# A two-layer transformer block on one NeuronCore: jobs of layer 0 by column range, and two modulation columns formed earlier

**Profile.** How to read it: one execution, slowest core, us unless ns; L and a number is a source line. 1 busy time by engine, 2 the same in 40 slices (tenths; PEclk the granted TensorE clock), 3 DMA queues, 4 the chain that set the end, 5 groups by cost and what they waited for, 6 DMA issues and landing times.

```text
span 1534.6 us, 21285 instructions
## 1 busy us (share of the span) xinstructions
PE 1458.8 (95%) x8124; PEld 1250.9 (82%) x8124; DVE 1026.4 (67%) x1556; ACT 537.0 (35%) x819; POOL 70.6 (5%) x107
## 2 busy tenths in 40 slices
PE   6998889999999999999999989988899999999999
PEld 3787778788878888888888878867698888888887
DVE  5578777759985666666766678776747655555555
ACT  4342565424332222222212225465525333232331
POOL 0023200000000000000000000320000000000000
PEclk9999999999999999999999999999999999999999
DMA  9632000232652433243333412300011332222234
GB/s 386 246 128 97 23 9 9 83 110 69 206 164 97 150 109 116 91 135 121 118 101 112 137 42 77 102 31 9 0 56 56 110 107 99 96 96 96 82 109 137
DMA packets 43265, 158.01 MB, mean 103 GB/s; under 512 B 5200, under 2 KB 6608, under 8 KB 42064
## 3 DMA queue, kind: packets, MB, share of 16 engines
q1 hardware_dynamic: 43216, 157.35, 30.0%
HBM read 155.23 MB, written 2.10 MB: 103 GB/s over the span
## 4 chain that ended last, share of the span: by engine, by line
PE 75%; DVE 15%; issue 4%; ACT 3%; DMA 2%; SPq 0%; POOL 0%; DVEq 0%; ACTq 0%; POOLq 0%
PE ps L599 56%; PE ps L548 6%; PE ps L550 5%; PE ps L549 5%; DVE ada_out L1198 2%; DVE w_lo L1183 2%; DVE tmp L1276 1%; DMA ada_step<-in_w_step 1%; DVE H_lo L1285 1%; DVE qkt L1463 1%; DVE prob L1510 1%; DVE ss L1265 1%; DVE pt_lo L1291 1%; PE ps L562 1%; DMA w_raw<-in_w_main 1%
## 5 line engine op out<-in xcount | busy, mean ns | idle before, releaser
L599 PE MATMUL ps<-H_hi,w_hi 128*128 128x512 f32 (+1 forms) x1280 | 388.1, 352 | 12.5 <-DVE tmp L1389 5.0
L599 PE MATMUL ps<-H_lo,w_hi 128*128 128x512 f32 (+1 forms) x1280 | 386.5, 350 | 0.0
L599 PE MATMUL ps<-H_hi,w_lo 128*128 128x512 f32 (+1 forms) x1280 | 386.2, 350 | 0.0
L896 ACT ACTIVATE w_hi<-w_raw 128x1024 fp32r<-128x1024 f32 x174 | 181.2, 1055 | 438.6 <-PE ps L599 383.3
L1298 DVE SCALAR_TENSOR_TENSOR X<-ps,mod,X 128x512 f32<-128x512 f32 (+1 forms) x296 | 180.9, 645 | 115.5 <-PE ps L599 85.0
L599 PEld LDWEIGHTS ps<-H_hi,w_hi 128*128 128x128 f32 x1280 | 214.7, 189 | 48.3 <-issue 9.8
L599 PEld LDWEIGHTS ps<-H_hi,w_lo 128*128 128x128 f32 x1280 | 214.8, 189 | 32.6
L599 PEld LDWEIGHTS ps<-H_lo,w_hi 128*128 128x128 f32 x1280 | 214.8, 189 | 31.9
L1183 DVE TENSOR_TENSOR w_lo<-w_raw,w_hi 128x1024 fp32r<-128x1024 f32 x174 | 215.6, 1249 | 33.4 <-ACT w_hi L896 30.5
L1625 DVE SCALAR_TENSOR_TENSOR tmp<-ps,vec,tmp 128x511 f32<-128x511 f32 (+1 forms) x132 | 87.3, 661 | 131.9 <-ACT tmp L1155 124.1
L599 PE MATMUL ps<-inner_hi,w_hi 128*128 128x512 f32 (+1 forms) x528 | 162.5, 357 | 2.5 <-DVE w_lo L1183 0.9
(11 more groups left out here) (180 smaller groups left out, 1999.2 us busy)
## 6 DMA issues: line engine op xcount, KB each, us to landing
w_raw<-in_w_main SPq DMA_DIRECT2D x176, 512.0 KB, 3.2
ada_raw<-in_w_ada SPq DMA_DIRECT2D x73, 512.0 KB, 4.2
ada_step<-in_w_step SPq DMA_DIRECT2D x7, 2048.0 KB, 14.1
hw_raw<-in_w_head SPq DMA_DIRECT2D x8, 320.0 KB, 3.0
X<-in_x SPq DMA_DIRECT2D x2, 1024.0 KB, 7.5
cb<-in_cvec SPq DMA_DIRECT2D x2, 1024.0 KB, 7.2
out_x<-X SPq DMA_DIRECT2D x8, 256.0 KB, 4.5
rtab<-in_rope SPq DMA_DIRECT2D x4, 384.0 KB, 7.0
```

Source lines behind the costliest of these rows:

```text
L599: ins = pe.matmul(job.ps(a, b), ww[:, wsl], xx[:, xk, a:b], start=first and n == 0, stop=last and n == 2)
L896: act.activation(w_hi[c % 4][:], w_raw[c % 2][:], ACT.Copy).then_inc(chunk_hi, 1)
```

**Starting point.**

| what | value |
|---|---|
| time, median of 3 runs (range) | 1542.56 us (1538.03 to 1544.17) |
| profiled execution: its time, its span | 1536.34 us, 1534.6 us |
| TensorE busy (PE) | 1458.8 us, 95% |
| VectorE busy (DVE) | 1026.4 us, 67% |
| ScalarE busy (ACT) | 537.0 us, 35% |
| chain that ended last, main lines | PE L599 56%, PE L548 6%, DVE L1198 2%, DVE w_lo L1183 2% |
| PE busy from 500 to 900 us (feed-forward of layer 0) | 400 of 400 us |
| PE's wait for the first latent copies, at 83.12 us | 0.56 us |
| one pass of a modulation column (L1198), mean | 1.25 us, 107 of them |
| raw weight chunk, modulation column: size | 512 KB each |
| DMA rate, 76 to 78 us and 88 to 90 us | 297 GB/s, 408 GB/s |

**Computes.**

```python
D_MODEL, SEQ, CTX_LEN, DEPTH, D_FF = 1024, 512, 256, 2, 2816
for i in range(DEPTH):
    sh1x, sc1x, g1x, sh2x, sc2x, g2x = adaln(c, ada_w[i], ada_b[i])        # silu(c) @ w + b, six parts of 1024
    sh1c, sc1c, g1c, sh2c, sc2c, g2c = adaln(c_ctx, ada_w[i], ada_b[i])
    hx = rmsnorm(x, norm1_g[i]) * (1 + sc1x) + sh1x
    hc = rmsnorm(ctx, norm1_g[i]) * (1 + sc1c) + sh1c
    (qn_x, qr_x, kn_x, kr_x, v_x), rest_x = mixer_features(hx, *feat_w, rope)   # h @ w_in: latents (448 columns),
    (qn_c, qr_c, kn_c, kr_c, v_c), rest_c = mixer_features(hc, *feat_w, None)   # pool and gates (1024 columns)
    ...
    x = x + g1x * mixer_output(attn_x, rest_x, *out_w)
    x = x + g2x * conv_ffn(rmsnorm(x, norm2_g[i]) * (1 + sc2x) + sh2x, *ffn_w)
    if i < DEPTH - 1:
        ...                                                                     # the same for ctx
def conv_ffn(h, w_up, w_conv, w_down):
    g, u = jnp.split(h @ w_up, 2, axis=-1)
    return (jax.nn.silu(dwconv3(g, w_conv)) * u) @ w_down
```

**Patch.** In the a2 jobs and in the `up` and `down` jobs of the feed-forward loop, a job of layer 0 now does all its matmuls of one column range and then all of the other: x first in even jobs, ctx first in odd ones. Layer 1 has one range in these jobs. Of the six modulation columns formed among the a2 jobs, two are formed before VectorE waits for the latents' squares; the other four follow jobs 0, 1, 2 and 4, where six followed jobs 0 to 4 and 6. The loads move with them: the first two columns are loaded ahead of weight chunks 6 to 9, and the next two after those chunks.

```diff
--- before.py
+++ after.py
@@ -326,7 +326,8 @@
     PE_SQUARES = (1, 3, 5)
     DVE_SQUARES = (0, 2, 4, 6, 7)
 
-    AFTER_A2 = (1, 1, 1, 1, 1, 0, 1, 0)
+    ADA_EARLY = 2
+    AFTER_A2 = (1, 1, 1, 0, 1, 0, 0, 0)
     IN_U0, IN_FF = ((3, 2), (2, 2)), ((2, 1), (1, 1))
 
 
@@ -390,13 +391,16 @@
                 load(4)
                 load(5)
             load_head(HEADS * L + 1)
+            if L == 0:
+                sp.wait_ge(ada_rows_done, STEPS)
+                for n in range(ADA_EARLY):
+                    load_ada(n)
             for j in range(4):
                 load(c0 + 6 + j)
             if L == 0:
-                sp.wait_ge(ada_rows_done, STEPS)
-                for n in range(2):
-                    load_ada(n)
-            n = 2
+                for n in range(ADA_EARLY):
+                    load_ada(ADA_EARLY + n)
+            n = 2 * ADA_EARLY
             for j in range(8):
                 load(c0 + 10 + j)
                 if L == 0 and AFTER_A2[j] and n < ADA_A2:
@@ -602,6 +606,10 @@
 
         def slot(c):
             return w_hi[c % 4], w_lo[c % 4]
+
+        def turn_about(sg, n):
+
+            return sg[::-1] if n % 2 else sg
 
         pe.wait_ge(consts, 6)
         pe.wait_ge(csil_done, 1)
@@ -653,8 +661,9 @@
                 job, c = Job(JOB["a2", L][j]), c0 + C_A2 + j
                 pe.wait_ge(chunk_lo, c + 1)
                 job.open(pe)
-                for kk in range(KD):
-                    last = part(job, sg, slot(c), P * kk, H, kk, kk == 0, kk == KD - 1)
+                for one in turn_about(sg, j):
+                    for kk in range(KD):
+                        last = part(job, [one], slot(c), P * kk, H, kk, kk == 0, kk == KD - 1)
                 job.filled(last)
 
             def pool_project(m):
@@ -846,8 +855,9 @@
                     job = Job(jn + n, i, 24)
                     pe.wait_ge(chunk_lo, c + n + 1 + 12 * i)
                     job.open(pe)
-                    for kk in range(KD):
-                        last = part(job, sg, slot(c + n), P * kk, H, kk, kk == 0, kk == KD - 1)
+                    for one in turn_about(sg, n):
+                        for kk in range(KD):
+                            last = part(job, [one], slot(c + n), P * kk, H, kk, kk == 0, kk == KD - 1)
                     job.filled(last)
 
             def down(jn, c, p, buf, i, per_j, per_c):
@@ -857,8 +867,9 @@
                 for m in range(KD):
                     job = Job(jn + m, i, per_j)
                     job.open(pe)
-                    for kk in range(2):
-                        last = part(job, sg, slot(c + kk), P * m, x, kk, kk == 0, kk == 1)
+                    for one in turn_about(sg, m):
+                        for kk in range(2):
+                            last = part(job, [one], slot(c + kk), P * m, x, kk, kk == 0, kk == 1)
                     job.filled(last)
 
             up_first(JOB["u0", L], c0 + C_FF)
@@ -1368,6 +1379,11 @@
                                          ALU.mult).then_inc(tab_ok[L], 1)
             dve.tensor_scalar(qg[:, 0:1], V(L, V_QN), SCALE, None, ALU.mult).then_inc(tab_ok[L], 1)
             ada = 0
+            if L == 0:
+                dve.wait_ge(cb_ok, 1)
+                for ada in range(ADA_EARLY):
+                    ada_column(ada, 0, 4 * STEPS + ada, 2)
+                ada += 1
             dve.wait_ge(lat_sq[L], LAT_SQ[L])
             for g, n in enumerate((QR, KVR, ROPE)):
                 dve.tensor_scalar(lat_ss[:, g], lat_ss[:, g], 1.0 / n, EPS, ALU.mult, ALU.add).then_inc(lat_ms[L], 1)
@@ -1422,8 +1438,6 @@
                             ins = lo_half(kvl[1][:], job.ps(0, NT), kvl[0][:], V(L, V_KVC))
                         job.last_read(ins)
                 if L == 0 and AFTER_A2[j]:
-                    if ada == 0:
-                        dve.wait_ge(cb_ok, 1)
                     ada_column(ada, 0, 4 * STEPS + ada, 2)
                     ada += 1
                     if ada == ADA_A2:
```

**Outcome.** About level: a run takes 0.34% less time than it did.

The changed kernel took 1533.29 us (median of 20 runs), the kernel before 1538.15 us (median of 20 runs, the first three among them): a ratio of 0.9966, with a 95% interval of 0.9951 to 0.9981, so 2.9 to 7.5 us faster. Ratios and their intervals come from the fast runs alone (here 19 and 18 runs; 5078.19 us of the changed kernel and 1812.77 and 2901.57 us of before are left out) and are not quotients of the medians. The first three runs of before had a median of 1542.56 us. The profiled execution after took 1533.17 us with a span of 1531.4 us.

A forecast was written before the change was run, and what follows sets the result against it. TensorE was taken to bound the kernel where the change acts. Grouping's some 2 us and 0.5 us around the input projections made about 2.5 us less: 1540 us, between 1535 and 1545 us.

The forecast's parts named there:

- one pace for the alternating order: Layer 0's a2, up and down jobs: alternating 512- and 256-column matmuls take 0.347 us a pair, against 0.345 us grouped.
- the 2 us booked: Grouping in layer 0's a2, up and down jobs: about 1.2 ns saved on each of 1632 pairs, some 2 us.
- the delay: Around the input projections: weight chunk 6, queued behind the two columns' 1 MB, lands 2.6 to 3.5 us later.
- the net at 0.5 us: Input projections: gain at the later wait, mostly given back by a longer wait at the second a2 job; 0.5 us counted.
- the shortening: TensorE's 5.03 us wait for an eviction could shrink by 2.5 to 3.7 us, as one column no longer precedes it.
- 2.5 us off the median of three runs: Whole kernel: some 2 us from grouping and 0.5 us from the columns, about 2.5 us less, giving 1540 us.

**Why the prediction missed.**

The prediction was 1540 us, between 1535 and 1545; measured were 1533.29 us against 1538.15 us, a ratio of 0.9966 (0.9951 to 0.9981). The direction was right and the change is within 0.5%, but the time is 1.7 us below the range.

**The main cause of the gain is the grouping, in a way that the prediction did not have.** With alternating widths TensorE has two paces, 0.347 and 0.353 us for a pair of one 512-column and one 256-column matmul, at full clock and never idle (579 and 568 matmuls in 100 us of the feed-forward loop). In each of three profiled executions the loop kept to one of them after its first jobs. By span times granted clock, which takes most of what the low clock cost out of a time, 11 of 29 runs of the kernel before were in the group of the longer pace, 7.8 us longer by the medians (1543.3 against 1535.5 us); with the grouping, alone or with the columns, none of 31 was. With the grouping alone the ratio was 0.9975 (0.9952 to 0.9997). As an estimate, 11/29 of 7.8 us is 3.0 us on the mean, the larger part of the 5.2 us that the ratio of the whole change makes of 1538.15 us.

**The step that failed: one pace for the alternating order.** The prediction read 0.347 us a pair from one stretch of one execution, took runs of one width as 0.345 us and booked 2 us in every run (1.2 ns a pair; its rows give 1.4, which is within their rounding). In the loop, runs of one width took 0.120 and 0.227 us, 0.347 together, and each turn from 256 to 512 columns a little more. So where the loop has the pace of 0.347 us the grouping gives nothing: from one block of down jobs to the next the loop takes 50.04 us in place of 49.92, and the runs with grouping alone had the median of the quick-paced runs of before (1535.6 and 1535.5 us). Where the loop has the pace of 0.353 us (50.88 us) it gives nearly 8 us. That the 2 us booked lie near the 3.0 us of the mean is luck. The trace before the change held the hint: its first jobs of the loop, around 395 us, run at 1.06 us for three pairs, and behind a wait at 438 us at 1.04.

**The columns: the directions were right, the sizes off.** The prediction counted one wait of TensorE for VectorE around the input projections; there are two, an early one of 0.56 us and a later one of 5.03 us. It saw that two modulation columns fit into VectorE's wait for the squares (which fell from 5.28 to 0.26 us), that their loads delay weight chunk 6, and that TensorE's later wait, for an eviction ahead of the seventh input-projection job, shrinks. It put the delay at 2.6 to 3.5 us and the net at 0.5 us. Measured, the chunk came 1.09 us later; TensorE's early wait grew from 0.56 to 2.03 us and the later one fell from 5.03 to 1.4 us. But the later wait fell mostly because TensorE came to it later: VectorE began its string of work 1.10 us later and ran it in 2.09 us less, so the eviction came 0.99 us earlier, and counted from the first of these jobs TensorE took up the seventh 0.58 us sooner. The 0.5 us is thus near what came, in part by luck, as the delay and the shortening were both smaller than thought. The columns' whole gain is larger. By medians of the quick-paced runs it is 1.9 us without the grouping (1533.6 against 1535.5) and 2.3 us with it (1533.3 against 1535.6); six to nineteen runs stand behind each, and no interval is given. With the columns alone and all runs counted the ratio was 1.000 (0.9973 to 1.0026), so the timing by itself does not show this part.

**The low clock was put at nothing in the sum.** Before, the granted clock was 0.83 from 120 to 140 us, around the end of the 5.03 us wait, and 0.83 again from 160 to 180 us; after, it was 1.00 in both, with a new low stretch that makes 0.91 from 80 to 100 us, behind the 2.03 us wait. From the seventh job to the first head's projections the changed kernel took 16.75 us in place of 18.61, and from there to the output projection 134.50 in place of 136.19. These 3.6 us are of one profile each, and that the clock makes them is inferred: no run changed the clock alone. With one column ahead of the awaited eviction cut to 64 of its 1024 terms, and nothing else changed, the wait fell to 1.60 us, the clock stayed full from 120 to 140 us, and the quick-paced runs had a median of 1528.9 us, 6.6 us below those of before: more than the wait itself, and more than putting two columns forward brings with its earlier loads.

**The starting point.** The prediction took 2.5 us off the median of three runs, 1542.56 us. Twenty runs of the same kernel, these three among them, gave 1538.15 us. This is 4.4 of the 6.7 us by which 1540 lies above the measured time. Two of the three were above 1542 us, as most runs in the group of the longer pace are; their clocks were not listed, so that they belong to it is inferred.

Left open: why the alternating order has two paces, and what decides between them at a wait. One pair in three is longer in the slow one, and a turn from 256 to 512 columns costs some hundredths of a microsecond in grouped orders too. The counts at the pace of 0.353 us, 11 of 29 and later 10 of 17, show only that it is frequent. Open is also why the later wait fell only to 2.97 us with the columns alone.

**What to carry to other kernels.**

Where a loop is bound by TensorE, read its pace in several stretches and executions, and put span times granted clock of all runs side by side: two groups in it can mean two paces, and the main part of the loop in one profile shows only one of them. Group matmuls of one width over a whole job where the order is free; with runs of three (the width changed at every third matmul) no gain was measured (ratio 0.999, 0.9971 to 1.001). Work moved into a wait is not worth what the next wait loses: here that wait lost 3.63 us, and the job behind it came 0.58 us sooner. And a wait of TensorE can cost more than its own time where a low clock follows it, as the one of 5.03 us did here.

**What the runs showed of the hardware.**

- The same stream of matmuls ran at 0.347 or at 0.353 us a pair at full granted clock, 100% busy in both. The pace held for some 460 us, to the end of the loop, and changed at a wait of only 0.53 us (into the slow one) or 0.67 us (out of it); behind another wait of 0.56 us it stayed as it was.
- Uniform runs took 0.227 us for 512 columns and 0.120 us for 256, with one weight load for each matmul. The Trainium skill ("TensorE: Matmul & The Clock Gate", section "Back-to-back issue gap") gives N/2.4 + 2.5 ns for an isolated matmul at the full clock, an estimate of 0.216 and 0.109 us here. The traces show about 11 ns more for each matmul. The same section of the Trainium skill says that in a stream of weight loads and matmuls both set the spacing; no run here leaves the weight loads out, so that they make the 11 ns is not shown.
- Behind the 5.03 us wait of the kernel before, the granted clock from 131.96 to 136 us was 0.50, and TensorE did 13 recorded matmuls in these 4.04 us. That is the lower of two levels, 1.2 and 2.4 GHz, which the Trainium skill names ("TensorE: Matmul & The Clock Gate", section "The HAM clock gate"); the row agrees.

```profile
131.96:136.00 4.04, 4.04 (x13) 3.46 (x14) 4.04 (x4) 0.00 (x0) 2.22 (x5) 0.50 0.27 101
```

- A pass of VectorE over 1024 elements took 1.22 us at 115.11 us, with GpSimd idle, and up to 2.53 us between 120 and 140 us, where GpSimd was busy for 13.34 us before the change and 11.37 us after it. That GpSimd makes them longer is not shown.
